# Attention pairs between chunks of a chunk-by-chunk input projection, in a two-layer diffusion step

### Which function is being tuned?

```python
def latent_layer(x, ...):
    parts = split_proj(modulate(x) @ w_in)         # 1024 -> 3584 columns
    ya = chunk_mlp(au, av) * silu(az)              # A: 128x128 position mixing
    yb = short_conv(bb, bc, bh) * silu(bz)         # B: width-3 convolution
    yc = window_attn(cq, ck, cv, ...) * silu(cz)   # C: +-128 tokens, rotary, sink
    yd = neighbourhood_attn(dq, dk, dv, ...) * silu(dz)   # D: 8 x 16 window, learned bias
    return x + gate * (concatenate([ya, yb, yc, yd]) @ w_out)   # 1024 -> 1024
```

### What does the change do?

The work is cut into steps. A step is one chunk of 384 tokens of one tile (24 matmuls), and `STEPS` orders them: the first two tiles chunk by chunk together, then tile by tile. C's and D's tiles come first. Banks 0 to 2 hold the three chunks of a tile, each freed on its own (`free`), and the other five serve attention (scores two, turned probabilities two, one shared by outputs and the small work). Tables give each pair its step: scores behind step `S_AT`, turning two steps later, values three steps later. All engines walk the same list of steps. The layer loop is written out in Python instead of a hardware loop.

```diff
-TILES = [("av", 0), ("av", 1), ("az", 0), ("au", 0), ("az", 1), ("au", 1),
+TILES = [("ck", 0), ("cv", 0), ("cq", 0), ("cz", 0), ("cq", 1), ("cz", 1),
+         ("dk", 0), ("dv", 0), ("dq", 0), ("dz", 0), ("dk", 1), ("dv", 1), ("dq", 1), ("dz", 1),
...
+STEPS = [(n, c) for c in range(NCH) for n in range(2)] + [(n, c) for n in range(2, N_IN) for c in range(NCH)]
-GROUPS = (("D", 0), ("C", 0), ("C", 1), ("D", 1))
+GROUPS = (("C", 0), ("C", 1), ("D", 0), ("D", 1))
...
+        MOD_AT = [6 + r for r in range(KT)] + [84 + r for r in range(KT)] + [94 + r for r in range(KT)]
...
+        S_AT = {12 + p: p for p in range(18)} | {31 + p: 18 + p for p in range(9)} | {43 + p: 27 + p for p in range(9)}
+        T_AT = {s + 2: p for s, p in S_AT.items()}
+        V_AT = {s + 3: p for s, p in S_AT.items()}
...
+        ROPE_AT = {6: 0, 9: 1, 15: 2}
...
-        with nc.Fori(0, DEPTH) as layer:
+        for layer in range(DEPTH):
...
+                for g, (n, c) in enumerate(STEPS):
+                    if c == 0:
+                        pe.wait_ge(lo_ready, n + 1)
...
+                    if n >= 2:
+                        pe.wait_ge(free[c], n - 1)
+                    for k in order:
+                        if k == 4:
+                            misc(g)
+                        if n == 0:
+                            pe.wait_ge(h_odd if k % 2 else h_even, 4 * c + k // 2 + 1)
+                        last = products(n, k, c, order)
+                    last.then_inc(chunk_done, 1)
```

More of the change, by code:

```diff
@@ L76 @@
 N_CLASS = 3
-TABLES = 5
+TABLES = 4
 S_W = P + KR * KC
@@ new lines, in build, with low_at, read_count @@
+        V_GROUPS = [range(3 * j, min(3 * j + 3, V_CTX + 1)) for j in range(6)]
+        Y_ORDER = [4, 5, 6, 7, 2, 3, 0, 1]
+        POOL_Y = (0, 3, 5)
+        VECTOR_Y = (1, 2, 4, 6, 7)
+        OUT_0 = 3 * N_IN
+        DONE = {at: g + 1 for g, at in enumerate(STEPS)}
+        DONE |= {(n, c): NCH * n + c + 1 for n in range(N_IN, N_TILES) for c in range(NCH)}
+        def low_at(n):
+            return {2: 4, 3: 5}.get(n, 3 * n - 4)
+        def read_count(n):
+            return 1 if n == 0 else n
@@ L664, in _ @@
+                for n in range(N_IN + 2, N_TILES):
+                    low_half(n)
             @block.scalar
             def _(act):
+                loads = [0, 0]
                 def high_half(n):
-                    act.wait_ge(w_loaded[n % 2], 16 * (n // 2 + 1))
+                    b = 1 if n == 1 or (n > N_IN and n % 2) else 0
+                    loads[b] += 1
+                    act.wait_ge(w_loaded[b], 16 * loads[b])
                     if n >= 2:
-                        act.wait_ge(tile_done, n - 1)
@@ L839, in _, with products @@
             def _(pe):
-                with pe.If(layer > 0):
+                if layer > 0:
                     norm_spread(pe, layer_norm)
-                def products(p, k, order, chunks_=range(NCH)):
+                def products(n, k, c, order):
+                    bank = (3 if n == 1 else 0) + c
                     for w, h in ((w_hi, h_hi), (w_hi, h_lo), (w_lo, h_hi)):
-                        for c in chunks_:
-                            last = nc.tensor.matmul(psum[:, 3 * p + c, 0:CH], w[:, p, k, :],
-                                                    h[:, k, c * CH:(c + 1) * CH],
-                                                    start=(k == order[0] and w is w_hi and h is h_hi),
-                                                    stop=(k == order[-1] and w is w_lo))
-                    return last
@@ L881, in sums_of @@
+                        last = nc.tensor.matmul(psum[:, bank, 0:CH], w[:, n % 2, k, :], h[:, k, cols_of(c)],
+                                                start=(k == order[0] and w is w_hi and h is h_hi),
+                                                stop=(k == order[-1] and w is w_lo))
+                    return last
                 def sums_of(c):
@@ new lines, in _ @@
+                order = Y_ORDER
+                for f in range(KT):
+                    n = N_IN + f
+                    pe.wait_ge(lo_ready, n + 1)
+                    for c in range(NCH):
+                        if f == 0:
+                            pe.wait_ge(free[c], n - 1)
+                        else:
+                            pe.wait_ge(x_chunk, NCH * (f - 1) + c + 1)
+                        for at, k in enumerate(order):
+                            if at == 4:
+                                misc(3 * n + c)
+                            if f == 0 and at in POOL_Y:
+                                pe.wait_ge(y_low_p, len(POOL_Y) * c + POOL_Y.index(at) + 1)
+                            elif f == 0:
+                                pe.wait_ge(y_low_v, len(VECTOR_Y) * c + VECTOR_Y.index(at) + 1)
+                            last = products(n, k, c, order)
+                        last.then_inc(chunk_done, 1)
```

1322 lines of the change are left out of this document (683 added, 639 removed), and 6 rows, old and new, of the table TILES.

### Where does the old version spend its time?

One profiled execution on the slowest core, in us unless ns is written; L12 is line 12 of the kernel. 1 busy time (PEld: TensorE's weight loads), 2 busy tenths in 40 slices (PEclk: granted clock), 3 DMA queues, 4 the chain that ended last, 5 costly groups with the idle time before them and its releaser, 6 DMA issues. The chain is left out here.

```text
span 1339.2 us, 20069 instructions
## 1 busy us (share of the span) xinstructions
PE 1190.2 (89%) x7978; PEld 1106.1 (83%) x7978; DVE 614.7 (46%) x1160; ACT 388.4 (29%) x704; POOL 362.2 (27%) x218
## 2 busy tenths in 40 slices
PE   3689999999999789899938999999999977989993
PEld 1489999999999567599938998999999956758993
DVE  3722428666400788812455052652300078882345
ACT  3332100111112577721125110101111256762110
POOL 0332211224124641511124121112422465150210
PEclk9799999999999999999969999999999999999996
DMA  8711024333220200212160102321112010021313
GB/s 351 284 49 35 29 81 120 115 105 121 93 67 27 60 16 2 90 59 95 52 251 22 48 31 75 100 79 32 50 49 68 27 59 16 2 90 54 100 51 142
DMA packets 35942, 107.01 MB, mean 80 GB/s; under 512 B 5265, under 2 KB 14609, under 8 KB 34577
## 3 DMA queue, kind: packets, MB, share of 16 engines
q1 hardware_dynamic: 34128, 105.06, 23.0%
q10 hardware_dynamic: 1728, 0.79, 0.2%
HBM read 90.88 MB, written 14.94 MB: 79 GB/s over the span
## 5 line engine op out<-in xcount | busy, mean ns | idle before, releaser
L848 PE MATMUL psum<-h_hi,w_hi 128*128 128x384 f32 x1728 | 401.5, 337 | 29.1 <-DVE h_lo L1099 21.9
L848 PE MATMUL psum<-h_lo,w_hi 128*128 128x384 f32 x1728 | 398.8, 335 | 0.0
L848 PE MATMUL psum<-h_hi,w_lo 128*128 128x384 f32 x1728 | 398.3, 335 | 0.0
L848 PEld LDWEIGHTS psum<-h_hi,w_hi 128*128 128x128 f32 x1728 | 308.2, 189 | 35.1 <-issue 26.2
L848 PEld LDWEIGHTS psum<-h_lo,w_hi 128*128 128x128 f32 x1728 | 309.8, 188 | 0.0
L848 PEld LDWEIGHTS psum<-h_hi,w_lo 128*128 128x128 f32 x1728 | 309.3, 188 | 0.0
L591 POOL TENSOR_TENSOR w_lo<-w_raw,w_hi 128x1024 fp32r<-128x1024 f32 x56 | 139.8, 2496 | 593.7 <-ACT w_hi L670 593.7
L670 ACT CAST w_hi<-w_raw 128x1024 fp32r<-128x1024 f32 x72 | 75.5, 1048 | 221.7 <-PE psum L848 213.5
L1026 PE MATMUL psum<-ident,prob 128*128 128x128 f32 x512 | 80.9, 285 | 46.0 <-DVE prob L1305 29.5
L1026 PEld LDWEIGHTS psum<-ident,prob 128*128 128x128 f32 x512 | 55.4, 142 | 79.4 <-DVE prob L1305 71.3
L781 ACT ACTIVATE prob<-prob,stat 128x512 f32<-128x512 f32 (+2 forms) x144 | 96.6, 672 | 72.2 <-DVE stat L1295 71.9
(11 more groups left out here) (114 smaller groups left out, 968.4 us busy)
## 6 DMA issues: line engine op xcount, KB each, us to landing
w_raw<-in_w_tiles SPq DMA_DIRECT2D x72, 512.0 KB, 3.6
slots<-in_w_mod SPq DMA_DIRECT2D x32, 512.0 KB, 3.6
x_kept<-xy SPq DMA_DIRECT2D x16, 576.0 KB, 6.3
table<-in_rpb SPq DMA_DIRECT2D x48, 192.0 KB, 2.5
table<-x_kept SPq DMA_DIRECT2D x16, 576.0 KB, 3.9
slots<-in_w_mod SPq DMA_DIRECT2D x8, 1024.0 KB, 6.4
xy<-in_xT SPq DMA_DIRECT2D x8, 576.0 KB, 7.3
out_yT<-slots SPq DMA_DIRECT2D x8, 576.0 KB, 3.2
```

The lines of the kernel that those rows point to most:

```text
L848: last = nc.tensor.matmul(psum[:, 3 * p + c, 0:CH], w[:, p, k, :], h[:, k, c * CH:(c + 1) * CH], start=(k == order[0] and w is w_hi and h ...
```

### How long did it take before?

| what | value |
|---|---|
| runs: median, lowest, highest | 1347.1, 1342.14, 1347.66 us |
| profiled execution: span from its first to its last instruction | 1339.2 us |
| the profiled execution's own time, with what lies around the span | not recorded beside it |
| PE / PE weight loads busy | 1190.2 / 1106.1 us (89% / 83%) |
| DVE / ACT / POOL busy | 614.7 / 388.4 / 362.2 us |
| PE matmuls | 7978, of which 5184 in the projections (L848) |
| mean granted clock of PE | 0.972 |

### What was predicted before the run?

PE bounds the kernel, full in projections, waiting in attention for DVE's division and ACT's copy. Span 1339.2 - 62.0 - 8.3 - 10.0 - 6.4 + 9.0 = 1261.5 us, with 7.9 around it 1269 us; range 1248 to 1315.

### What happened to the run time?

Change in run time: -2.6%.

| | before | after |
|---|---|---|
| median of the runs (lowest to highest) | 1345.9 us (1342.1 to 1347.7) | 1308.3 us (1307.3 to 1309.0) |
| ratio, 95% interval | | 0.9736 (0.9701 to 0.9771) |
| span of the profiled execution | 1339.2 us | 1305.9 us |
| mean granted clock of PE | 0.972 | 0.964 |

What follows compares the result with a forecast made beforehand.

Steps and rivals of the forecast that it cites:

- Attention between the steps: Both attention stages: pairs spread between projection steps lose their waits, 101.5 us of pair work a layer stays; 62 us gained.
- The new order of products costs nothing by itself: Projection steps: 24 matmuls chunk by chunk take 4.16 us a step, so the order adds nothing.
- New waits: Where attention begins, PE waits for the first pair's bias, 4 us a layer; with mixing 9 us in all.
- a slow clock behind a wait: Rival: PE's clock falls in the attention bursts, as seen behind a wait; up to 83 us more, 1352 us; chance 0.03.
- Layer start by chunks: Start of both layers: PE starts sooner, two tiles done at 82.3 and 724.9; 10 us gained.
- five steps of 4.16 behind it: Layer start: after a first step ending about 61.5 and 704.1, five steps run at 4.16 us each.
- The layer loop written out: Start of layer 2: DVE's first two norm operations lose unexplained waits of 5.60 and 3.05; 6.4 us gained.
- Small work: Transposes, mixing and sums inside steps: mixing waits (5.3) and the weight loop's end (3.0) go; 8.3 us gained.
- the pairs that wait as before: Rival in attention: the engines' own pace makes PE wait, so 45.3 us of waits stay; 1314 us; chance 0.07.
- the late code: Rival across the unrolled kernel: straight code is fetched late, 10 to 59 us more, 1279 to 1328 us; chance 0.06.
- VectorE became late: Rival in the 72 steps with a pair: DVE becomes the bound; at 9 us a step 1393 us; chance 0.09.
- the signs named for "wrong": Pair step clearly over 7.3 us; turning or scores waiting for DVE every step; spread issue gaps; clock below 0.9, steps 12-54.

Runs made afterwards that it cites:

- experiment 1: Changed kernel with the layer's own third of the modulation moved from steps 6 to 18 to steps 62 to 74: 1282.6 us.
- Experiments 2 to 4: Changed kernel with turning ahead of values and scores, 1297.6 us; with scores set apart into the next step's products, 1312.6 us; with both, 1310.3 us.

### Why was the prediction wrong, by its own steps?

**Attention between the steps: right in mechanism.** Both large waits are gone, steps with pairs show no idle time, VectorE is busy for 118.1 of 265.1 us there (45%, less than the 50 to 70 named). The pairs' own time on PE was estimated at 101.5 us a layer; in experiment 1, where nothing waits, scores, turning and values of steps 12 to 54 take 101.0 and 101.1 by PE's timeline. So the size stands too, if what is lost between pairs and products is counted apart, as here.

**"The new order of products costs nothing by itself": failed.** It was read from the earlier trace rows, where products follow products. In steps 17 to 61 the products take 23.4 us more in two layers (11.6 + 11.8). The 3.12 of a pair in the earlier trace rows was read among pairs, and no row of before had a pair behind a product. Among pairs the shape changes three times a pair (scores, turning, values, scores), and these three are in the 3.12; behind products it changes four times. The sum had no term for the fourth, nor for the borders of mixing and of steps with a part of a pair. Experiments 2 to 4 and the timeline beside them name the price, 0.15 to 0.21 a change.

**New waits, "4 us a layer" where attention begins: mis-sized.** Steps 12 to 16 take 95.3 us in two layers and 63.1 in experiment 1: 32.2 in place of 8. PE's recorded idle time there is 9.8 and 9.3 (47.09 - 37.27, 48.17 - 38.85); the other 13 us are the sums, 3.2, which experiment 1 moved away too, and work that took longer, at a granted clock of 0.89 and 0.86. The prediction counted VectorE's load rightly (some 45 us ahead of the first bias) and took the first bias to be the one place that pays. In the first layer PE paid at four: 2.6 for a bank (L1244), 1.4 for a bias, 1.6 at the values of step 15, 4.2 for the row copy behind the rope. Behind the first and the last of them the clock was down, behind the other two it was not. The steps behind the first and the second:

```profile
125.58:134.12 8.54, 7.10 (x40) 6.66 (x40) 8.12 (x14) 1.68 (x5) 0.00 (x0) 0.80 0.75 239
134.12:140.26 6.14, 6.14 (x48) 5.81 (x46) 5.97 (x14) 2.97 (x8) 0.00 (x0) 1.00 0.04 11
```

The cost of a slow clock behind a wait was in the earlier trace rows and was used for a rival only. The bound of 10 a layer was too low.

**Layer start by chunks, -10: wrong sign.** In the first layer two tiles are done at 91.80, not 82.3 (87.2 before). For the second layer, the first sum of squares, right behind the last product, and the start of the matrices with which PE spreads the norm, before (PE, then VectorE):

```profile
673.54 0.72 PE L193 MATMUL psum<-slots,prob 128*128 128x1 f32 x6
```
```profile
687.32 1.85 DVE L229 TENSOR_SCALAR slots<-ident,prob 128x128 f32<-128x128 f32 x9
```

and after:

```profile
659.75 0.72 PE L188 MATMUL psum<-slots,prob 128*128 128x1 f32 x6
```
```profile
667.02 1.85 DVE L224 TENSOR_SCALAR slots<-ident,small 128x128 f32<-128x128 f32 x9
```

Two tiles are done 714.43 - 667.02 = 47.4 behind the matrices, before 731.9 - 687.3 = 44.6. Together the start costs 4.6 + 2.8 = 7.4 instead of giving 10. The step that failed is "five steps of 4.16 behind it", on the condition that POOL, ACT and DVE keep 8.3 us a chunk. They didn't: in the first layer the five steps took 27.6 in place of 20.8, steps 2 and 4 alone 5.39 and 8.36, and the first step ended at 64.16, not 61.5. The trace of before had the hint. Four scalings on VectorE, with POOL idle, and four with the POOL operation of 693.11 beside them:

```profile
46.59 3.00 DVE L1107 SCALAR_TENSOR_TENSOR slots<-xy,mod,slots 128x1024 f32<-128x1024 f32 x4 [1.97 <-ACT slots L677]
...
692.12 5.09 DVE L1107 SCALAR_TENSOR_TENSOR slots<-xy,mod,slots 128x1024 f32<-128x1024 f32 x4 [2.95 <-ACT slots L677]
```

**The layer loop written out: right in size.** From the last product to the matrices 13.8 us before, 7.3 after: 6.5 where 6.4 was predicted. No run writes out the loop alone.

**Small work: far more than 8.3.** Between two tiles done and the end of the input stage, before, 352.3 and 344.8 us held 26 tiles of 12.46: 49.2 us of other things. Now turning of C's, A's and D's first values, mixing and sums take some 9.8 a layer in the steps (mixing 0.81 six times, the sums 0.57, each group of turns 0.14 to 0.25), and 2.8 in the first layer's output stage: 22.4. The gain is 26.8. The 8.3 held only two rows of waits. PE's recorded idle time in those two stretches of before is 16.7 (352.30 - 342.66 and 344.80 - 337.72); in what form PE lost the rest was not tried.

The sum nearly closes. Against 1261.5 stand 17.4 (layer start), 24.2 (steps 12 to 16) and 23.4 (products), less 18.5 (small work) = 46.5; measured are 1305.9 - 1261.5 = 44.4. The sums of steps 15 and 16, 2.3 us, stand in the second term and in the last. The forecast of the time is nearer, 39 us off, by luck: it added 7.9 for what lies around the span, where the profiled execution has 1.9 (1307.8 - 1305.9). It is luck too that the time lies inside the range: without the rivals the range ended at 1292, and the pairs that wait as before and the late code, for which it went up to 1315, did not come.

**The rivals.** VectorE became late, but in five steps and not in 72: it is busy for 34.8 of 47.1 us there. The pairs do not wait as before. Late code doesn't show: the one row for "issue", 3.2 us, is the wait of the values of step 15 in both layers, which begin at 147.11 in the first, right behind the copy of the first modulation sum (L1198, 146.59 + 0.42), and with the sums moved (experiment 1) the row is gone. Inside the steps the clock fell behind waits only; in the 265.10 us with the transposes of over thirty pairs among the products it was 1.00, so the rule on transposes of the Trainium skill, "TensorE: Matmul & The Clock Gate", section Part 4: PE-mode transpose, did not show here either. Of the signs named for "wrong", two came true: a step with a pair over 7.3 us, and a clock under 0.9 between steps 12 and 54.

### What carries over to other kernels?

Work that is put between matmuls of another shape has a price at its borders that no wait shows: compare starts, on both sides, and order the inserted pieces so that the shape changes as seldom as possible. When a chain is spread over steps, list for every step what else stands in front of its links on each engine, and who shares its bank; one rope in front of a link cost here three quarters of what the time of fourteen multiplies did. Before a part of VectorE's work is given to POOL, look whether they meet in time: the sign is the same shape with two durations.

### What was not expected of the hardware?

A change of the array's shape on PE (`128*128`, `128*64`, `64*128`) cost 0.14 to 0.21 us, with no wait recorded. A VectorE piece of 0.6 us took 2.29 and 2.71 where it met a POOL subtraction of 2.35 and 2.67. A wait of 4.2 us on PE cost 6.5: behind it the work of 3.1 us took 5.4, and the granted clock of that stretch was 0.54, where the 1.4 and 1.6 us waits shortly before had 1.00 behind them:

```profile
159.42:164.86 5.44, 5.44 (x41) 4.66 (x41) 0.75 (x2) 1.17 (x2) 0.00 (x0) 0.54 0.00 0
```
